# Five sublayer borders of a transformer-like block: the squares folded to one tile, and one product with ones at another place

## The chip, the cores and the metric

The kernel runs on one core of a Trainium2 chip. The metric is the device time of one execution in microseconds (us). The engines are TensorE (PE, with PEld for its weight loads), VectorE (DVE), ScalarE (ACT), GpSimd (POOL) and SyncE (SP), which issues most DMAs. Each engine takes its instructions in the order of the program; semaphores tie the engines together. Three runs of the kernel before took 1481.82, 1482.68 and 1484.03 us; the median is 1482.68.

## The reference

The input is x with 256 positions and 1024 features, all in float32. Six sublayers run one after another: a convolution mixer, forgetting attention, a short convolution mixer, a second convolution mixer, a block of three attention branches, and a feed-forward sublayer. Each has the form

```
h = x * rsqrt(mean(x*x, axis=-1) + eps) * g     # RMS norm over the 1024 features
x = x + mixer(h @ w_in ...) @ w_out
```

What matters here is the norm at the start of sublayers 2 to 6. The mean of the squares runs over 1024 features, which lie over 128 partitions and 8 tiles. A sum over tiles can be made by VectorE or by accumulation in PSUM; the sum over partitions is made by a product with a matrix of ones.

## The kernel before

x is kept transposed as `xT`, 8 tiles k=0 to 7 of 128 features by 256 positions. `sqb`, `xh` and `xl` have the same shape. Most products are made in float32 precision from three single-pass products: weights and activations are each split in a high part (`whi`, `xh`) and a low part (`wlo`, `xl`), and `wh*xh`, `wh*xl` and `wl*xh` are summed (a triple, lines 752 to 754).

Weights come by DMA into a ring of 3 units. A unit is cut in halves (mostly 8 x 128 x 128 weights). For each half ScalarE casts the high part (L371) and VectorE or GpSimd subtracts to get the low part (L380). There are 4 buffers of halves. The function `ahead(u)` says how far these splits may go when unit u of the present stage is reached: three splits beyond the last half of u. `act_ahead` and `dve_ahead` issue the splits up to there, at the place where they are called.

The border. Between two sublayers, `out_pe` makes the last output products in four groups g=0 to 3, each of which gives two tiles of x. `out_dve` (L931) adds each group to `xT` (L942, semaphore `x_done`), `out_act` (L922) and `rms_act` (L693) take squares of the new tiles into `sqb` (`rms_square`, L542, two tiles each, semaphore `sq_done`) and make `xh` from x times the gain (`raw_high`, L561), and VectorE makes `xl` (`raw_low`, L566). So TensorE starts the next sublayer with x that is not normalized yet: `proj_raw` (L742) multiplies the weights with raw x, and the result is scaled by the inverse root mean square afterwards (`raw_scale`, L736).

The sum of squares runs beside that. VectorE folds the tiles pairwise (`rms_fold`, L546): call i=0 adds tiles 2, 3 to tiles 0, 1, and call i=1 adds tiles 4, 5. TensorE then multiplies ones with tiles 0, 1, 6 and 7 of `sqb` (`rms_pe`, L715; fp32 products, two passes each, line 720 in the profile). It does so in `proj_raw`, in the first half (a=0) of the first unit (`opens`), behind k=5. ScalarE takes the root (L697), VectorE the reciprocal into `rr` (`rms_dve`, L725), and after that VectorE makes the normalized tiles in `sqb` (`norm_dve_all`, L730), from which `xh` and `xl` are made anew (L708, L712) for the later units of the sublayer. In the first unit, product k waits until `raw_low` has made tile k (`rl_done`).

There are five borders, ph=1 to 5. The first unit has two halves at ph=2 to 5. At ph=1, the forget gates of the attention, it has one half.

The order on VectorE behind the last x addition (g=3) is: `rms_fold` i=1, `raw_low` of tiles 6 and 7, `dve_ahead(u)`, and then the next stage, which begins with `rms_dve`.

Of the kernel before, what the change touches and what calls it, by code (L numbers as in the profile page):

```python
# [20 lines left out]
ALU = mybir.AluOpType  # L21
# [4 lines left out]
S = 256  # L26
TB = S // P
D = 1024
KD = D // P
# [74 lines left out]
def program(nc, t, out):  # L104
    ctx = ExitStack()
    with ctx:
        place = [(nc.sbuf_base + 31) // 32 * 32]

        def sb(name, cols, rows=P, dt=F32):

            at = place[0]
            place[0] += (4 * cols + 31) // 32 * 32
            return nc.alloc_sbuf_tensor_at(name, [rows, cols], dt, offset=at)
# [5 lines left out]
        def sem(name):  # L119
            return ctx.enter_context(nc.semaphore(name))  # L120
# [4 lines left out]
        ones = cst[:, C_ONE:C_ONE + P]  # L125
        blk64 = cst[:, C_B64:C_B64 + P]
        xT = sb("xT", KD * S)[:, :].rearrange("p (k t) -> p k t", t=S)
        sqb = sb("sqb", KD * S)[:, :].rearrange("p (k t) -> p k t", t=S)
# [67 lines left out]
        def norm_g(i, k):  # L196
            return cols[:, 8 * i + k:8 * i + k + 1]
# [43 lines left out]
        sq_done = sem("sq_done")  # L241
        ss_done = sem("ss_done")
# [9 lines left out]
        def wait(eng, s, value):  # L252
            if value > 0:
                eng.wait_ge(s, value)
# [62 lines left out]
        def hs(u):  # L317

            return range(first_half[u], first_half[u + 1] if u + 1 < len(first_half) else len(halves))

        def last(u):
            return hs(u)[-1]
# [73 lines left out]
        def take_bank(pe, g):  # L396

            if g >= 2:
                wait(pe, *groups[g - 2])
            return bank[g % 2]  # L400
# [136 lines left out]
        rms_bank = [bank[7 if ph in (0, 2) else 3 if ph == 1 else 2] for ph in range(NPH)]  # L537
# [6 lines left out]
        sq_folded = sem("sq_folded")  # L544

        def rms_fold(dve, ph, i):  # L546

            dve.wait_ge(sq_done, 4 * ph + i + 2)
            wait(dve, sq_folded, 2 * ph - 1 if i else 0)
            nc.vector.tensor_tensor(sqb[:, 0:2, :], sqb[:, 0:2, :], sqb[:, 2 * i + 2:2 * i + 4, :], ALU.add).then_inc(sq_folded, 1)  # L550

        RAW = (1, 2, 3, 4, 5)
        RESPLIT = (1, 2, 4, 5)
# [9 lines left out]
        def raw_low(dve, ph, g):  # L563
            for k in (2 * g, 2 * g + 1):
                dve.wait_ge(rh_done, KD * RAW.index(ph) + k + 1)
                nc.vector.scalar_tensor_tensor(xl[:, k, :], xT[:, k, :], norm_g(GAIN[ph], k), xh[:, k, :].bitcast(F32),  # L566
                                               ALU.mult, ALU.subtract).then_inc(rl_done, 1)
# [145 lines left out]
                                    xh[:, 2 * g:2 * g + 2, :].bitcast(F32), ALU.subtract).then_inc(xn_done, 1)  # L713

        def rms_pe(pe, ph):  # L715
            pe.wait_ge(sq_folded, 2 * ph)
            for k in (0, 1, 6, 7):
                if k == 6:
                    pe.wait_ge(sq_done, 4 * ph + k // 2 + 1)
                mm = nc.tensor.matmul(rms_bank[ph][:, 0:S], ones, sqb[:, k, :], start=(k == 0), stop=(k == 7))  # L720
            mm.then_inc(ss_done, 1)

        def rms_dve(dve, ph):
            dve.wait_ge(std_done, ph + 1)
# [17 lines left out]
        def proj_raw(pe, g, u, ph, opens=False, ends=False):  # L742

            b = f_bank if g is None else take_bank(pe, g)
            for a, h in enumerate(hs(u)):
                o = b[:, a * S:(a + 1) * S]
                split_ready(pe, h)
                wh, wl = piece(whi, h), piece(wlo, h)
                for k in range(KD):
                    if opens and a == 0:  # L750
                        pe.wait_ge(rl_done, KD * RAW.index(ph) + k + 1)
                    nc.tensor.matmul(o, wh[:, k, :], xh[:, k, :], start=(k == 0), stop=False)
                    nc.tensor.matmul(o, wh[:, k, :], xl[:, k, :], start=False, stop=False)
                    mm = nc.tensor.matmul(o, wl[:, k, :], xh[:, k, :], start=False, stop=(k == KD - 1))
                    if ends and h == last(u) and k in (1, 3, 5):
                        mm.then_inc(raw_used, 1)
                    if opens and a == 0 and k == KD - 3:
                        rms_pe(pe, ph)
                mm.then_inc(half_done, 1)

# [158 lines left out]
        def dve_ahead(dve, u):  # L919
            lo_dve_to(dve, ahead(u))  # L920
# [10 lines left out]
        def out_dve(dve, n):  # L931
            end = n["out"][-1][0]
            for kb, g, u in n["out"]:
                if kb < end or g < 3:
                    dve_ahead(dve, u)
                if kb == end:
                    if g >= 1:
                        raw_low(dve, n["ph"] + 1, g - 1)
                    if g == 2:
                        rms_fold(dve, n["ph"] + 1, 0)  # L940
                    group_done(dve, u)
                    nc.vector.tensor_tensor(xT[:, 2 * g:2 * g + 2, :], out_bank(n, g)[:, :].rearrange("p (a t) -> p a t", t=S),  # L942
                                            xT[:, 2 * g:2 * g + 2, :], ALU.add).then_inc(x_done, 1)
                    if g == 3:
                        rms_fold(dve, n["ph"] + 1, 1)
                        raw_low(dve, n["ph"] + 1, 3)
                        dve_ahead(dve, u)

        def out_act_ffn(act, n):
# [1773 lines left out]
```

## Time and profile before

| | |
|---|---|
| median of three runs | 1482.68 us |
| span of the profiled execution | 1481.5 us |
| PE busy | 1460.5 us, 99% |
| PEld busy | 1296.3 us, 88% |
| DVE busy | 1063.4 us, 72% |
| ACT busy | 849.3 us, 57% |
| POOL busy | 480.2 us, 32% |
| L720, PE, products with ones | 40 rows, 9.5 us busy, 0.377 to 0.381 us each |
| L550, DVE, folds | 10 rows, 6.8 us, 0.677 to 0.687 us each |

The span goes from the first instruction to the last. The profile gives no other time for the profiled execution; the median of the runs is 1.2 us longer than its span. Products of TensorE overlap: an ordinary triple's products start 0.12 us apart and count 0.28 us each, so it is starts that tell how fast TensorE goes. In a timeline a row is: start, duration, engine, line, operation, output and inputs, shape, count of merged instructions, and in brackets the idle time of the engine before it with what ended it.

The five borders lie at 241, 515, 746, 969 and 1291 us.

### The profile page before, as it was taken

What the parts mean: (1) busy time and instruction counts of PE and PEld (TensorE: products, weight loads), DVE (VectorE), ACT (ScalarE), POOL (GpSimd) and SP (SyncE); (2) the same over time, 40 slices, a digit from 0 to 9 for tenths busy, and PEclk for the clock granted to TensorE, in tenths of its full rate; (3) what the DMA queues carried; (4) which work ended last, traced back from release to release, by engine and by line L of the source; (5) the groups of instructions that cost most, each with busy time, mean ns of one, the idle gap of its engine ahead of it and who ended that gap; (6) DMA issues with size and microseconds to landing.
All of it is one profiled execution on the core that took longest, in us unless ns stands there. A gap on an engine that the chain in (4) does not pass through costs nothing.

```text
span 1481.5 us, 25118 instructions
## 1 busy us (share of the span) xinstructions
PE 1460.5 (99%) x9279; PEld 1296.3 (88%) x9279; DVE 1063.4 (72%) x2227; ACT 849.3 (57%) x1618; POOL 480.2 (32%) x451
## 2 busy tenths in 40 slices
PE   8999999999999999999999999999999999999999
PEld 6888899998889988888988888999887779988887
DVE  5899767555787698877599997565357777786632
ACT  4567766545566555555456777455546666556542
POOL 2777622433333200000047784054741002000033
PEclk9999999999999999999999999999999999999999
DMA  7555365666644477875644545555762224576663
GB/s 204 151 157 152 129 201 171 217 175 150 138 146 144 143 195 206 212 191 179 190 124 142 143 142 165 176 137 170 206 183 86 86 86 138 151 204 190 175 198 112
DMA packets 308110, 239.40 MB, mean 162 GB/s; under 512 B 18017, under 2 KB 286707, under 8 KB 307988
## 3 DMA queue, kind: packets, MB, share of 16 engines
q1 hardware_dynamic: 295816, 228.70, 53.1%
q10 hardware_dynamic: 12172, 9.10, 2.7%
q8 instruction: 74, 1.21, 0.4%
q14 instruction: 48, 0.39, 0.1%
HBM read 236.02 MB, written 1.75 MB: 161 GB/s over the span
## 4 chain that ended last, share of the span: by engine, by line
PE 66%; DVE 23%; issue 5%; ACT 4%; POOL 2%; DMA 1%; DVEq 0%; POOLq 0%; SPq 0%; ACTq 0%
PE bank L809 12%; DVE bank L1210 11%; PE bank L811 6%; PE bank L884 3%; PE bank L886 3%; PE bank L885 3%; PE bank L787 3%; PE bank L1738 3%; PE bank L1740 3%; PE bank L1739 3%; DVE wlo L380 3%; PE bank L2098 3%; PE bank L1365 2%; PE bank L791 1%; PE bank L906 1%
## 5 line engine op out<-in xcount | busy, mean ns | idle before, releaser
L380 POOL TENSOR_TENSOR wlo<-ring,whi 128x1024 fp32r<-128x1024 f32 x93 | 232.3, 2505 | 844.8 <-ACT whi L371 844.7
L371 ACT CAST whi<-ring 128x1024 fp32r<-128x1024 f32 x336 | 345.2, 1046 | 195.3 <-PE bank L1740 49.5
L380 DVE TENSOR_TENSOR wlo<-ring,whi 128x1024 fp32r<-128x1024 f32 (+1 forms) x243 | 298.5, 1249 | 146.1 <-ACT whi L371 145.3
L787 PE MATMUL bank<-sqb,ring 128*128 128x256 f32 x1504 | 333.3, 382 | 1.0 <-DVE sqb L666 0.8
L787 PEld LDWEIGHTS bank<-sqb,ring 128*128 128x128 f32 x1504 | 284.8, 191 | 48.3 <-issue 6.4
L809 PE MATMUL bank<-xhl,whi 128*128 128x512 f32 x768 | 271.4, 399 | 1.3 <-DVE xhl L712 1.3
L1210 DVE SCALAR_TENSOR_TENSOR bank<-scratch,convw,bank 128x256 f32<-128x256 f32 x600 | 240.4, 480 | 0.0
L1120 POOL TENSOR_TENSOR scratch<-scratch 128x256 f32<-128x256 f32 x288 | 199.8, 732 | 99.8 <-ACT scratch L1062 76.3
L811 PE MATMUL bank<-xhl,wlo 128*128 128x256 f32 x768 | 215.1, 280 | 0.0
L809 PEld LDWEIGHTS bank<-xhl,whi 128*128 128x128 f32 x768 | 144.2, 188 | 37.3 <-issue 2.0
L1062 ACT ACTIVATE scratch<-scratch,convw 128x256 f32<-128x256 f32 x320 | 146.3, 499 | 47.7 <-POOL scratch L1120 47.0
L884 PE MATMUL bank<-y_hi,whi 128*128 128x256 f32 x512 | 146.1, 285 | 1.9 <-DVE wlo L380 1.8
L811 PEld LDWEIGHTS bank<-xhl,wlo 128*128 128x128 f32 x768 | 144.9, 189 | 0.0
L885 PE MATMUL bank<-y_lo,whi 128*128 128x256 f32 x512 | 144.8, 283 | 0.0
L886 PE MATMUL bank<-y_hi,wlo 128*128 128x256 f32 x512 | 144.8, 283 | 0.0
L1738 PE MATMUL bank<-xhl,whi 128*128 128x256 f32 x384 | 110.2, 287 | 0.8 <-DVE qk L1698 0.8
L1739 PE MATMUL bank<-xhl,whi 128*128 128x256 f32 x384 | 108.6, 283 | 0.0
L1740 PE MATMUL bank<-xhl,wlo 128*128 128x256 f32 x384 | 108.6, 283 | 0.0
L884 PEld LDWEIGHTS bank<-y_hi,whi 128*128 128x128 f32 x512 | 98.2, 192 | 2.7 <-ACT whi L371 2.2
L885 PEld LDWEIGHTS bank<-y_lo,whi 128*128 128x128 f32 x512 | 98.2, 192 | 0.1
L886 PEld LDWEIGHTS bank<-y_hi,wlo 128*128 128x128 f32 x512 | 98.2, 192 | 0.0
L1413 ACT ACTIVATE scratch<-scratch,small 128x128 f32<-128x128 f32 (+1 forms) x120 | 50.9, 426 | 46.7 <-DVE small L1403 46.7
(328 smaller groups left out, 2766.6 us busy)
## 6 DMA issues: line engine op xcount, KB each, us to landing
ring<-in_a_w_in_dram SPq DMA_DIRECT2D x64, 512.0 KB, 5.1
ring<-in_b_w_in_dram SPq DMA_DIRECT2D x32, 1024.0 KB, 6.0
ring<-in_c_w_in_dram SPq DMA_DIRECT2D x64, 512.0 KB, 5.3
ring<-in_w_in_dram SPq DMA_DIRECT2D x26, 1024.0 KB, 5.4
ring<-in_w_ffn_in_dram SPq DMA_DIRECT2D x44, 512.0 KB, 5.0
ring<-in_a_w_in_dram SPq DMA_DIRECT2D x16, 1024.0 KB, 5.1
ring<-in_a_w_out_dram SPq DMA_DIRECT2D x16, 1024.0 KB, 5.4
ring<-in_w_ffn_out_dram SPq DMA_DIRECT2D x10, 1024.0 KB, 5.0
```

What stands on the lines that cost most here:

```text
L371: nc.scalar.copy(piece(whi, h)[:, :, 0:n], src).then_inc(hi_done, 1)
L380: engine.tensor_tensor(piece(wlo, h)[:, :, 0:n], src, piece(whi, h)[:, :, 0:n].bitcast(F32), ALU.subtract).then_inc(done, 1)
L787: mm = nc.tensor.matmul(o, halves[h][1][:, k, :], sqb[:, k, :], start=(k == 0), stop=(k == KD - 1))
L809: nc.tensor.matmul(o[:, :], wh[:, k, :], xhl[:, k, :, :].rearrange("p s t -> p (s t)"), start=(k == 0), stop=False, skip_group_check=True)
L811: mm = nc.tensor.matmul(o[:, 0:S], wl[:, k, :], xh[:, k, :], start=False, stop=(k == KD - 1), skip_group_check=True)
L884: nc.tensor.matmul(o, wh[:, k, :], hi[:, kk, :], start=first, stop=False, skip_group_check=True)
L885: nc.tensor.matmul(o, wh[:, k, :], lo[:, kk, :], start=False, stop=False, skip_group_check=True)
L886: mm = nc.tensor.matmul(o, wl[:, k, :], hi[:, kk, :], start=False, stop=end, skip_group_check=True)
L1120: nc.gpsimd.tensor_tensor(to, a, tmp[:, (first + i) % 4, :], ALU.add)\
L1210: ins = nc.vector.scalar_tensor_tensor(to[:, a, :], src, w, to[:, a, :], ALU.mult, ALU.add)
L1738: nc.tensor.matmul(o, wh, xh[:, k, :], start=first, stop=False, skip_group_check=True)
L1739: nc.tensor.matmul(o, wh, xl[:, k, :], start=False, stop=False, skip_group_check=True)
```

## The change

`rms_fold` has four calls instead of two: i=2 adds tiles 6, 7 to tiles 0, 1, and i=3 adds tile 1 to tile 0 (256 columns only), so that tile 0 holds the whole sum over tiles. Calls 2 and 3 stand behind `raw_low` of the last group and ahead of `dve_ahead`. `rms_pe` becomes one fp32 product with tile 0, which waits for all four folds. It is issued behind the last product of the half where the first unit has one half (ph=1), and behind k=1 of the second half elsewhere.

```diff
         def rms_fold(dve, ph, i):
-            dve.wait_ge(sq_done, 4 * ph + i + 2)
-            wait(dve, sq_folded, 2 * ph - 1 if i else 0)
-            nc.vector.tensor_tensor(sqb[:, 0:2, :], sqb[:, 0:2, :], sqb[:, 2 * i + 2:2 * i + 4, :], ALU.add).then_inc(sq_folded, 1)
+            wait(dve, sq_folded, 4 * (ph - 1) + i if i else 0)
+            if i < 3:
+                dve.wait_ge(sq_done, 4 * ph + i + 2)
+                nc.vector.tensor_tensor(sqb[:, 0:2, :], sqb[:, 0:2, :], sqb[:, 2 * i + 2:2 * i + 4, :], ALU.add).then_inc(sq_folded, 1)
+            else:
+                nc.vector.tensor_tensor(sqb[:, 0, :], sqb[:, 0, :], sqb[:, 1, :], ALU.add).then_inc(sq_folded, 1)
...
         def rms_pe(pe, ph):
-            pe.wait_ge(sq_folded, 2 * ph)
-            for k in (0, 1, 6, 7):
-                if k == 6:
-                    pe.wait_ge(sq_done, 4 * ph + k // 2 + 1)
-                mm = nc.tensor.matmul(rms_bank[ph][:, 0:S], ones, sqb[:, k, :], start=(k == 0), stop=(k == 7))
-            mm.then_inc(ss_done, 1)
+            pe.wait_ge(sq_folded, 4 * ph)
+            nc.tensor.matmul(rms_bank[ph][:, 0:S], ones, sqb[:, 0, :], start=True, stop=True).then_inc(ss_done, 1)
...
-                    if opens and a == 0 and k == KD - 3:
+                    if opens and (a, k) == ((0, KD - 1) if len(hs(u)) == 1 else (1, 1)):
                         rms_pe(pe, ph)
...
                     if g == 3:
                         rms_fold(dve, n["ph"] + 1, 1)
                         raw_low(dve, n["ph"] + 1, 3)
+                        rms_fold(dve, n["ph"] + 1, 2)
+                        rms_fold(dve, n["ph"] + 1, 3)
                         dve_ahead(dve, u)
```

## Rows read from the trace of the kernel before

**Rows 1.** Page, busy time of each engine: us, share of span, instructions.

```profile
PE 1460.5 (99%) x9279; PEld 1296.3 (88%) x9279; DVE 1063.4 (72%) x2227; ACT 849.3 (57%) x1618; POOL 480.2 (32%) x451
```

**Rows 2.** Chain that ended last, at the borders: start us, us, what.

```profile
241.12 1.73 PE bank L720 x8
...
516.16 2.27 DVE wlo L380 x2
518.62 1.76 DVE rr L725
...
745.94 1.74 PE bank L720 x8
748.28 1.76 DVE rr L725
...
969.35 1.95 DVE wlo L380 x2
971.54 1.75 DVE rr L725
...
1293.02 1.15 DVE wlo L380
```

**Rows 3.** Timeline of PE at border 3.

```profile
745.77 1.89 PE L720 MATMUL bank<-sqb,cst 128*128 128x256 f32 x8
747.32 0.47 PE L752 MATMUL bank<-xhl,whi 128*128 128x256 f32 x1
747.86 0.28 PE L752 MATMUL bank<-xhl,whi 128*128 128x256 f32 x1
748.21 0.28 PE L752 MATMUL bank<-xhl,whi 128*128 128x256 f32 x1
...
751.09 14.19 PE L787 MATMUL bank<-sqb,ring 128*128 128x256 f32 x65
```

**Rows 4.** Timeline of DVE at border 3.

```profile
744.42 0.68 DVE L550 TENSOR_TENSOR sqb<-sqb 128x512 f32<-128x512 f32 x1
745.61 0.89 DVE L566 SCALAR_TENSOR_TENSOR xhl<-xT,cols,xhl 128x256 fp32r<-128x256 f32 x2 [0.50 <-ACT xhl L561]
746.41 1.22 DVE L380 TENSOR_TENSOR wlo<-ring,whi 128x1024 fp32r<-128x1024 f32 x1
```

**Rows 5.** Timeline of ACT at border 3.

```profile
747.70 0.48 ACT L697 ACTIVATE std<-bank,small 128x256 f32<-128x256 f32 x1 [0.43 <-PE bank L720]
```

**Rows 6.** Timeline of PE at border 5, start of the second half.

```profile
1294.30 0.35 PE L752 MATMUL bank<-xhl,whi 128*128 128x256 f32 x1 [0.21 <-DVE wlo L380]
```

**Rows 7.** Timelines of DVE and PE at border 1, DVE at border 5.

```profile
240.85 0.89 DVE L566 SCALAR_TENSOR_TENSOR xhl<-xT,cols,xhl 128x256 fp32r<-128x256 f32 x2 [0.56 <-ACT xhl L561]
...
243.40 0.28 PE L1738 MATMUL bank<-xhl,whi 128*128 128x256 f32 x1
...
1295.20 1.75 DVE L725 RECIPROCAL rr<-std 128x256 f32<-128x256 f32 x1
```

**Rows 8.** Timeline of DVE behind border 2.

```profile
526.45 0.41 DVE L1925 TENSOR_TENSOR scratch<-scratch 128x256 f32<-128x256 f32 x1
526.90 0.35 DVE L1927 TENSOR_SCALAR scratch<-scratch,cols 128x256 f32<-128x256 f32 x1
```

**Rows 9.** Waits of PE behind borders 2, 4, 5: us, times, longest.

```profile
PE bank L809 <- DVE xhl L712: 0.5, 1, 0.5
PE bank L752 <- DVE scratch L1925: 0.2, 1, 0.2
...
PE bank L752 <- DVE qk L2264: 0.6, 1, 0.6
...
PE bank L809 <- DVE xhl L712: 0.9, 1, 0.9
```

**Rows 10.** Stretches (busy us of PE, PEld, DVE, ACT, POOL; PEclk; DMA) and PE's timeline.

```profile
744.00:756.00 12.00, 12.00 (x78) 11.22 (x77) 10.41 (x23) 6.01 (x10) 0.00 (x0) 1.00 0.32 88
1024.00:1028.00 4.00, 4.00 (x26) 3.94 (x25) 0.00 (x0) 0.00 (x0) 0.00 (x0) 0.57 0.61 216
...
1018.76 3.76 PE L2456 MATMUL bank<-vb,qk 128*128 128x30 f32 x32
```

## Prediction

> **What bounds the kernel now.** I read the page's busy times first [rows 1]: TensorE is busy for 99% of the span, so time is lost only where TensorE is made to wait, or won only where it gets less to do. Its 1460.5 us of 1481.5 leave 21 us of idle time in the whole run. Then I read the chain of waits around the five borders [rows 2], because a busy share says nothing of what decides there. At border 1 the chain runs through TensorE's own products (L720). At borders 2 to 5 it runs through VectorE: the reciprocal L725 that turns the root mean square into its inverse, or the last `raw_low` and the `wlo` subtraction behind it. So at four borders of five the moment at which L725 starts is on the path that sets the end, and TensorE is not. The timelines of border 3 [rows 3 to 5] show the order of events, and the waits of TensorE behind the borders [rows 9] show that nothing is spare there: TensorE already waits 0.2 us for L1925 and 0.5 for L712 at border 2, 0.6 for L2264 at border 4 and 0.9 for L712 at border 5, all of them VectorE work that stands behind L725.
>
> **What is removed.** The eight L720 rows of a border are four fp32 products of two passes each. Border 3: they start at 745.77 and the ordinary product after them at 747.32, but that one lasts 0.47 and not 0.28, and the next triple comes at 747.86 where triples stand 0.36 apart, so it counts from 747.50 [rows 3]. That is 1.73 us, 0.216 a pass, as the chain has it too (1.74) [rows 2]. One product stays: 0.43. So TensorE has 1.30 us less to do per border, 6.5 us in all. This is the most the change can give, and it does so only where TensorE finds its next work ready.
>
> **What TensorE finds in place of it.** Products k=6 and 7 of the first half need `raw_low` of the last two tiles. On border 3 those two L566 instructions start at 745.61 and end at 746.49 [rows 4]; TensorE would come to k=6 at 745.77. The four products filled exactly that wait. I call the end of this `raw_low` R: 241.74 at border 1 [rows 7], then 516.16, 746.49, 969.35 and 1293.02 [rows 2 and 4]. TensorE leaves k=7 at about R + 0.13 + 0.36, the 0.13 being the time from the end of a VectorE instruction to the product that waits for it: at border 5 the first `wlo` ends at 1293.02 + 1.15 = 1294.17 and the product starts at 1294.30 [rows 2, 6].
>
> **What VectorE gets.** Two folds are put between `raw_low(3)` and `dve_ahead`. The fold of two tiles is the operation of L550, 0.68 us, 0.60 of it before the next instruction starts [rows 4]. The fold of one tile is 128x256 with the same operands; the nearest row is L1925, 0.41, and a dependent instruction follows it 0.04 later (526.45 + 0.41 to 526.90) [rows 8]. Ends for that cost: 0.35, the one-operand L1927, and 0.68, the double size; I take 0.41, the same operation and size. With overlap the pair ends at R + 1.06, and the `wlo` behind it starts 1.05 later than before. Which half that `wlo` is decides everything: `ahead(u)` goes three splits past the last one of `u`, and the g=2 call has made one of them, so the first subtraction of the g=3 call is the second half of the first unit. Border 5 shows this: TensorE waits for it at the start of the second half [rows 6]. On border 3 it ended at 747.63 and TensorE came at 748.21 [rows 3, 4], 0.45 us to spare after the 0.13; 1.05 is more than that.
>
> So at borders 2 to 5: `wlo` ends at R + 2.19 (0.08 earlier start by overlap, 1.05, 1.22), the second half starts at R + 2.32, its k=0 and k=1 take 0.72, and the ones product starts at R + 3.04. Both waits of the product (the fold, R + 1.06) are long over; what places it is its position. The square root starts 0.42 after the start of the last pass (border 3: 745.77 + 7 x 0.216 = 747.28, L697 at 747.70) [rows 3, 5], so at R + 3.04 + 0.22 + 0.42 = R + 3.68, ends 0.48 later, and L725 starts at R + 4.22 with some 0.06 between. The subtraction that follows the first is over by then (R + 3.4), so VectorE is free.
>
> L725 start, after against before [rows 2, 7]:
> border 2: 520.38 against 518.62, +1.76
> border 3: 750.71 against 748.28, +2.43
> border 4: 973.57 against 971.54, +2.03
> border 5: 1297.24 against 1295.20, +2.04
>
> The sum is 8.26 us. The four differ because before, VectorE was still in its `wlo` subtractions at borders 2, 4 and 5 when the root was ready, which hides part of the delay, and at border 3 it stood idle.
>
> **Border 1** has a first unit of one half, and the product stands behind its k=7. It waits for the fold: 241.74 + 1.06 + 0.13 = 242.93, and leaves at 243.36. Before, the next line L1738 started at 243.40 [rows 7]. Gain of 1.30 and idle time of 1.26 cancel: -0.04. L725 is 0.7 later here, but the chain leaves TensorE nowhere near, so I count it at nothing; without that cover it costs 0.7.
>
> **Does it carry to the end?** TensorE's own delay at border 3 is 1.03: the ones product ends at R + 3.47 = 749.96, and what follows it, k=2 of the second half, stood at 748.21 + 0.72 = 748.93 [rows 3]. Borders 2 and 4 have the same shape; border 5 gets 1.4 (1296.49 against 1294.30 + 0.79) [rows 6]. That is less than VectorE's 1.8 to 2.0, and the waits say that TensorE runs into VectorE's work soon after. At border 3 the next unit reads the normalized tiles: L787 started at 751.09 without a wait [rows 3]; its first tile is now ready at 750.71 + 1.79 + 0.48 + 0.13 = 753.11, 2.0 later, and behind it comes the convolution stage, whose chain is VectorE's L1210. I take VectorE's 2.43. Between borders TensorE is full, so nothing gives the time back. The edits move no DMA issue; the queues of SyncE and GpSimd shift with the engines they wait for. No wait is added ahead of work of ScalarE except the later root: its `whi` casts behind L697 start some 2.5 us later (750.17 for the root at border 3 against 747.70), and feed subtractions that stand behind L725 anyway.
>
> Span 1481.5 - 0.04 + 8.26 = 1489.7. The profile gives the span alone for its execution; the median of the runs, 1482.68, lies 1.2 above it. Forecast: 1482.7 + 8.2 = **1490.9 us**, +0.55%.
>
> **Clock.** TensorE will stand idle for about 2.3 of the 3.0 us between k=5 and the second half at border 3 (R + 2.32 = 748.81, less the old L720 start 745.77, less 0.72 of work), alike at 2 and 4 and longer at 5. In the trace of before the granted clock has a mean of 0.57 from 1024 to 1028 us, that is the 1.2 GHz level for most of it, after 32 products of 30 columns in 3.76 us, though TensorE counts as busy there [rows 10]; around border 3 it is 1.00, 2.4 GHz, but no gap of 2 us was there. The fall took 4 x 0.43 = 1.7 us of full clock. The Trainium skill, TensorE: Matmul & The Clock Gate, section "HAM oscillation — how this bites in real kernels", says that a wait between groups of matmuls can send the engine back to half its clock, so that the next group starts cold. By that rule each of the borders could fall, a rival below.
>
> **The rivals.**
> (a) Faster. The 6.5 us of products go and their place is not filled by waits: 1482.7 - 6.5 = 1476.2. It decides where `raw_low`, both folds and the subtraction come before TensorE needs them, that is R before 745.4 and `wlo` before 748.2 on border 3. R is 746.49 [rows 4], so the rows speak against it; for it speaks only TensorE's 99%.
> (b) Only TensorE's own delay counts, and VectorE's is absorbed: 0 + 1.0 + 2.1 + 1.0 + 1.4 = 5.5, 1488.2. Speaks for it: the spare time of later stages is not all seen. Against: the waits [rows 9].
> (c) The clock falls in the new gaps: 1.7 us each, from one to four of them on top, 1492.6 to 1497.7. Part of it would lie beside VectorE's delay.
> (d) The delays of a border are given back later (21 us of idle time exist) or L725 is not delayed since the product gets ahead: about 1482.7, within 0.2%.
>
> **Chances.** Forecast 0.62, (a) 0.05, (b) 0.13, (c) 0.13, (d) 0.07. The range: the single-tile fold (0.35 to 0.68) moves every term by -0.06 to +0.27, so four terms by -0.2 to +1.1; with (b) and one fall of the clock it is 1487.2 to 1493.8. Under 0.2% (3.0 us) a measurement of this kernel can't be told from no change: faster 0.05, within 0.07, slower 0.88.
>
> **What would show it.** In the profile after: two L752 triples behind k=5 that wait for VectorE's L566, then a wait of the second half's first product for `wlo` at all of borders 2 to 5, some 1.8 us long; the second and third fold right behind L566; L697 about 2.5 us later against R than now; L725 at R + 4.2. If the second half starts at once, my reading of which half the `wlo` is was wrong. If these hold and the time is still near 1482.7, the step from L725 to the end is wrong. A granted clock of 0.5 behind a border would be (c).

## The result and the profile after

The changed kernel took 1491.53 us (median of 6 runs, 1488.48 to 1495.39) against 1483.36 us for the kernel before in the same session: ratio 1.0054, 95% interval 1.0042 to 1.0067, that is 6.2 to 9.9 us slower. Measured again beside the experiments it was 1.0045 (1.0029 to 1.0061). The forecast was 1490.9 us.

The profiled execution has a span of 1491.8 us and took 1493.62. First the page, to set against [rows 1]:

```profile
PE 1458.8 (98%) x9249; PEld 1294.8 (87%) x9249; DVE 1066.9 (72%) x2237; ACT 849.1 (57%) x1618; POOL 480.0 (32%) x451
```

TensorE has less busy time and VectorE 3.5 us more; nothing here tells of 10 us. The waits of TensorE do (us in all, times, longest):

```profile
PE bank L751 <- DVE wlo L380: 5.5, 4, 1.7
...
PE bank L751 <- DVE xhl L569: 1.9, 5, 1.0
...
PE bank L790 <- DVE xhl L715: 1.4, 1, 1.4
...
PE bank L786 <- DVE sqb L729: 0.9, 1, 0.9
PE bank L720 <- DVE sqb L553: 0.9, 2, 0.4
```

The four products had filled a stretch in which TensorE now waits: once per border for the last `raw_low` (L569), four times for the `wlo` of the next half, twice for the single-tile fold (L553). L790 lies some 30 us behind border 4; its wait comes up again below. Border 3, to be read against [rows 3 to 5], VectorE, ScalarE, TensorE:

```profile
743.93 0.88 DVE L569 SCALAR_TENSOR_TENSOR xhl<-xT,cols,xhl 128x256 fp32r<-128x256 f32 x2 [0.50 <-ACT xhl L564]
744.74 0.68 DVE L551 TENSOR_TENSOR sqb<-sqb 128x512 f32<-128x512 f32 x1
745.46 0.42 DVE L553 TENSOR_TENSOR sqb<-sqb 128x256 f32<-128x256 f32 x1
745.80 1.22 DVE L380 TENSOR_TENSOR wlo<-ring,whi 128x1024 fp32r<-128x1024 f32 x1
...
749.16 1.75 DVE L724 RECIPROCAL rr<-std 128x256 f32<-128x256 f32 x1 [1.99 <-ACT std L700]
...
748.58 0.48 ACT L700 ACTIVATE std<-bank,small 128x256 f32<-128x256 f32 x1 [2.98 <-PE bank L720]
...
744.47 0.39 PE L751 MATMUL bank<-xhl,whi 128*128 128x256 f32 x1 [0.21 <-DVE xhl L569]
747.16 0.35 PE L751 MATMUL bank<-xhl,whi 128*128 128x256 f32 x1 [1.67 <-DVE wlo L380]
747.95 0.60 PE L720 MATMUL bank<-sqb,cst 128*128 128x256 f32 x2
751.58 5.63 PE L786 MATMUL bank<-sqb,ring 128*128 128x256 f32 x25 [0.89 <-DVE sqb L729]
```

With R = 743.93 + 0.88 = 744.81, the second half starts at R + 2.35 (predicted 2.32), the ones product at R + 3.14 (3.04), the root at R + 3.77 (3.68) and the reciprocal, now L724, at R + 4.35 (4.22). ScalarE waits 2.98 us for the product and VectorE 1.99 us for the root, where [rows 5] had 0.43 on ScalarE. Border 4 is another case:

```profile
970.17 0.68 DVE L551 TENSOR_TENSOR sqb<-sqb 128x512 f32<-128x512 f32 x1
970.89 0.42 DVE L553 TENSOR_TENSOR sqb<-sqb 128x256 f32<-128x256 f32 x1
971.23 2.35 DVE L380 TENSOR_TENSOR wlo<-ring,whi 128x1024 fp32r<-128x1024 f32 x2
973.50 1.75 DVE L724 RECIPROCAL rr<-std 128x256 f32<-128x256 f32 x1
...
971.37 0.70 PE L720 MATMUL bank<-sqb,cst 128*128 128x256 f32 x2 [0.44 <-DVE sqb L553]
972.60 0.35 PE L751 MATMUL bank<-xhl,whi 128*128 128x256 f32 x1 [0.53 <-DVE wlo L380]
```

Here the product stands behind the first half and waits for the fold; L724 starts at R + 3.24, as soon as VectorE is through with two `wlo`.

**Where the 10.3 us of span are.** The table takes the starts of L725 (or its like) and the ends R of the last `raw_low` from the timelines of each kernel, in us. "Stage k" goes from L725 at border k to the next R; stage 5 goes to the end. "Slow" is half the time that the granted clock stood at 1.2 GHz in stage 4.

```
profile            L725 - R at border 1..5          stage 1   stage 2   stage 3   stage 4   stage 5   slow
before             1.66  2.46  1.79  2.19  2.19     272.8     227.9     221.1     321.5     186.2     1.7
before, second     1.66  2.46  1.79  2.19  2.19     272.8     227.9     221.1     322.9     185.9     3.4
before, third      1.66  2.46  1.79  2.19  2.19     272.8     224.8     221.1     326.0     186.2     6.8
changed            2.36  4.34  4.34  3.25  4.27     271.4     224.8     221.1     327.0     187.0     6.8
changed, second    2.36  4.92  5.43  3.25  4.28     271.4     227.9     221.1     324.7     185.9     5.1
```

Changed against before, first profiles: L725 at borders 2 to 5 is 1.88 + 2.55 + 1.06 + 2.08 = 7.6 us later, border 1 with its stage 0.7 earlier, stage 2 3.0 shorter, stage 4 5.6 longer, stage 5 0.8 longer, and 0.2 at the start: 10.4, the difference of the spans within rounding. Stages 2, 4 and 5 don't show the change itself. Stage 2 and the clock of stage 4 have both values in the kernel before too, and stage 5 is back at 185.9 in the second profile of the changed kernel.

In stage 4 the column "slow" gives 5.1 us more, which is an upper bound: by the starts of TensorE's products, 4.6 us more than before are lost in the slow stretches. Another 1.2 us is one wait of 1.4 us (L790 for L715, 0.2 us in the kernel before), behind a weight cast of ScalarE that waited 5.7 us for its DMA and not 4.5. The second profile of the same changed kernel has 0.4 us there, so it is no fixed cost of the change. Over the whole study, five of nine profiles of kernels with added folds have this longer wait and none of the other five; whether the folds make it likelier is open.

### The profile page after: what moved, and what is told of

It reads as the page before. It is cut to its first block, busy times and chain, and to the rows that moved or that the text cites. A ratio compares the mean times of both kernels' runs of the same rounds, so it can differ in the third digit from the quotient of the medians.

```text
span 1491.8 us, 25073 instructions
## 1 busy us (share of the span) xinstructions
PE 1458.8 (98%) x9249; PEld 1294.8 (87%) x9249; DVE 1066.9 (72%) x2237; ACT 849.1 (57%) x1618; POOL 480.0 (32%) x451
## 3 DMA queue, kind: packets, MB, share of 16 engines
HBM read 236.02 MB, written 1.75 MB: 159 GB/s over the span
## 4 chain that ended last, share of the span: by engine, by line
PE 68%; DVE 21%; issue 5%; ACT 4%; POOL 2%; DMA 1%; DVEq 0%; POOLq 0%; SPq 0%; ACTq 0%
PE bank L808 12%; DVE bank L1211 11%; PE bank L810 6%; PE bank L883 3%; PE bank L885 3%; PE bank L884 3%; PE bank L1739 3%; PE bank L786 3%; PE bank L1741 3%; PE bank L1740 3%; PE bank L2099 3%; DVE wlo L380 3%; PE bank L1366 2%; PE bank L790 1%; PE bank L905 1%
## 5 line engine op out<-in xcount | busy, mean ns | idle before, releaser
L808 PEld LDWEIGHTS bank<-xhl,whi 128*128 128x128 f32 x768 | 144.1, 188 | 36.8 <-issue 2.7
L1739 PEld LDWEIGHTS bank<-xhl,whi 128*128 128x128 f32 x384 | 73.5, 191 | 3.8 <-ACT whi L371 2.5
```

What stands on the lines that cost most here:

```text
L808: nc.tensor.matmul(o[:, :], wh[:, k, :], xhl[:, k, :, :].rearrange("p s t -> p (s t)"), start=(k == 0), stop=False, skip_group_check=True)
L1739: nc.tensor.matmul(o, wh, xh[:, k, :], start=first, stop=False, skip_group_check=True)
```

## The experiments

Twelve runs, each timed (except two of the repeats) against the kernel before on the same chip.

**The two kernels again** (no edit).

> The changed kernel once more, beside the others on one chip. Its profiled execution ended 10.3 us later than the one of before, and a comparison of equal ScalarE instructions puts only part of that at the borders: the granted clock was at the 1.2 GHz level for 10.2 us from 1010 us on and for 3.4 us near 1273 us, against 3.4 us in all before, and the short convolution stage between borders 2 and 3 took 3.0 us less than before. If those two belong to the change, a second profile has them again (clock lost 5 us or more behind 1010 us, short stage 3 us faster). If they are chance of an execution, the second profile differs in them, while the times of L725 against the last raw_low (R) stay at R + 4.3 at borders 2, 3 and 5 and R + 3.2 at border 4. Time: 1488 to 1495 us.

Measured: 1493.9 us, 1.0045 (1.0029 to 1.0061). (The text above puts the long slow stretch of the first profile at 1010 us; in the time of the profile it begins at 1024 us.) L724 against R was as before at borders 1, 4 and 5, but at borders 2 and 3 the clock fell just as TensorE came out of its gap. Border 2, the timeline:

```profile
517.45 0.36 PE L751 MATMUL bank<-xhl,whi 128*128 128x256 f32 x1 [1.67 <-DVE wlo L380]
518.35 1.05 PE L720 MATMUL bank<-sqb,cst 128*128 128x256 f32 x2
```

and two stretches there (columns as in [rows 10]; the clock is the third number from the end):

```profile
514.00:518.00 4.00, 2.12 (x16) 1.74 (x15) 3.75 (x6) 1.87 (x3) 0.00 (x0) 1.00 0.00 0
518.00:522.00 4.00, 4.00 (x21) 3.82 (x20) 2.45 (x5) 2.35 (x3) 0.00 (x0) 0.57 0.84 235
```

TensorE was busy for 2.12 of 4 us, then had a mean clock of 0.57; the product that took 0.60 at border 3 of the first profile took 1.05. L724 came at R + 4.92 there and R + 5.43 at border 3. So rival (c) happens, in one of two profiles and at two of its borders, and costs 0.6 to 1.1 us each on the path to L724.

> The kernel before once more, with a profile of its own. In the six profiles so far the short convolution stage (L725 at border 2 to the last raw_low of border 3) took either 227.9 us or 224.8 us and nothing between, with products of the wide projections 0.353 us a pair apart in the one case and 0.347 in the other; the changed kernel showed both. If that is chance of an execution, this profile may show 224.8 where the first one of before had 227.9, with R + 1.8 to R + 2.5 for L725 as in the first. The stretch at 1.2 GHz behind 1018 to 1024 us was 3.4 us here at first, and 6.8 to 10.2 in all other kernels: if it is chance too, this profile can have 6.8 or more.

Measured: 1483.18 us, ratio 1.0 (0.9984 to 1.0016), the single runs from 1479.86 to 1489.58. Stage 2 was 227.9 again, the slow stretch 6.8 us long and not 3.4.

> A third profile of the kernel before, for the pace of the short stage alone. Two profiles of it had 227.9 us both times. If the pace is chance of an execution, as the two profiles of the changed kernel say (224.8 and 227.9), it may be 224.8 here; if it goes with the kernel, it is 227.9 again.

Measured: stage 2 224.8 us, with the clock slow for 10.2 us from 1017 us on and for 3.4 us near 1266 us. So a profile of the kernel before can have both of what I had seen in the changed one. It follows that neither belongs to the change, and that one profile of each kernel can't be subtracted as a whole, only border by border.

**The order on VectorE.** Edit, in the changed kernel:

```diff
                         raw_low(dve, n["ph"] + 1, 3)
+                        if n["ph"] + 1 in (2, 3, 5):
+                            lo_dve_to(dve, last(u) + 2)
                         rms_fold(dve, n["ph"] + 1, 2)
                         rms_fold(dve, n["ph"] + 1, 3)
```

> Only the place of one wlo subtraction differs from the changed kernel: at borders 2, 3 and 5 the low part of the first unit's second half comes ahead of the two new folds. Theory (the subtraction behind the folds holds TensorE back, the product's place holds the root back): second half starts at R + 1.27 and not R + 2.4, the folds end at R + 2.2, the ones product starts at R + 2.33, L725 at R + 3.5 and not R + 4.3; 0.8 us less at each of three borders, 2.4 less than the changed kernel, near 1489. Rival (clock and chance make the difference): no change beyond noise against the changed kernel. Rival (only TensorE's own delay counts): -0.7 at each border, 2.2 less.

Measured: 1487.55 us, 1.0017 (1.0005 to 1.0028) of before. Border 3, with R = 747.60:

```profile
747.52 1.22 DVE L380 TENSOR_TENSOR wlo<-ring,whi 128x1024 fp32r<-128x1024 f32 x1
748.65 0.69 DVE L551 TENSOR_TENSOR sqb<-sqb 128x512 f32<-128x512 f32 x1
...
751.17 1.75 DVE L724 RECIPROCAL rr<-std 128x256 f32<-128x256 f32 x1 [1.21 <-ACT std L700]
...
748.88 0.36 PE L751 MATMUL bank<-xhl,whi 128*128 128x256 f32 x1 [0.61 <-DVE wlo L380]
749.86 0.70 PE L720 MATMUL bank<-sqb,cst 128*128 128x256 f32 x2
```

The second half starts at R + 1.28 and L724 at R + 3.57, as expected. The gap ahead of the second half shrinks from 1.67 to 0.61. The time fell by more than the 2.4 us of the borders, by some 4 us as the ratios stand; the intervals allow 2.4. That the smaller gaps lose the clock less often fits (its timed runs had a mean clock of 0.998, the changed kernel's 0.995), but it is argued, not shown.

**The place of the product alone, in the changed kernel.** Edit:

```diff
-                    if opens and (a, k) == ((0, KD - 1) if len(hs(u)) == 1 else (1, 1)):
+                    if opens and (a, k) == (0, KD - 1):
```

> Only the place of the ones product differs from the changed kernel: behind the first half (k=7) at all borders, as the changed kernel has it at borders 1 and 4 already. Theory: the product starts at R + 1.1 (it waits for the last fold), ends before the wlo lets the second half start at R + 2.4, so TensorE loses nothing by it; L725 then starts when VectorE is free: R + 3.45 at border 2, R + 2.8 at border 3, R + 3.24 at border 5 in place of R + 4.3. That is 0.9 + 1.5 + 1.0 = 3.4 us less than the changed kernel, near 1488, and still 4 more than before. Rival (the place is harmless, the folds alone cost): the same time as the changed kernel.

Measured: 1486.93 us, 1.0013 (1.0000 to 1.0026). Border 3, R = 742.24:

```profile
743.22 1.22 DVE L380 TENSOR_TENSOR wlo<-ring,whi 128x1024 fp32r<-128x1024 f32 x1
744.67 1.75 DVE L724 RECIPROCAL rr<-std 128x256 f32<-128x256 f32 x1
...
743.36 0.70 PE L720 MATMUL bank<-sqb,cst 128*128 128x256 f32 x2 [0.44 <-DVE sqb L553]
744.59 0.35 PE L751 MATMUL bank<-xhl,whi 128*128 128x256 f32 x1 [0.53 <-DVE wlo L380]
```

The product fits in the wait for `wlo`: the second half starts at R + 2.35 with it as without it, and L724 at R + 2.43 and not R + 4.35. The late place is pure loss: 0.82 + 1.92 + 1.02 = 3.8 us by the borders, 4.7 us as the two ratios stand, of some 7. L724 at border 3 came 0.4 earlier than I expected (R + 2.8), and the "4 more than before" (1.0027) lies just outside the interval; the borders with stage 1 leave 3.1 us against before, 1.0021.

**The place alone, in the kernel before.** Edit: the same condition as the change has, with two folds and four products as before. (So four products stand at the late place, where the change has one.)

```diff
-                    if opens and a == 0 and k == KD - 3:
+                    if opens and (a, k) == ((0, KD - 1) if len(hs(u)) == 1 else (1, 1)):
```

> The kernel before with its two folds and four products with ones, but these issued where the changed kernel issues its one (behind k=1 of the second half at borders 2, 3 and 5, behind k=7 at borders 1 and 4). Theory: no fold delays wlo, the second half starts at R + 1.27, the products at R + 2.0, the root's input is ready at R + 3.9, L725 starts at R + 4.5 at borders 2, 3, 5 (against 2.5, 1.8, 2.2 before) and R + 3.0 at border 4 (2.2 before): 2.0 + 2.7 + 2.3 + 0.8 = 7.8 us later, about as slow as the changed kernel although nothing is added to VectorE. Rival (the folds on VectorE are the price, the place is free): no change against before. With the clock falling in the gap ahead of the second half in some executions, if the clock rival holds; the gap is only 0.8 us here, so it should not.

Measured: 1491.47 us, 1.0049 (1.0032 to 1.0067). L725 at R + 4.57, 4.58, 2.95 and 4.51 at borders 2 to 5, 8.0 us later in all than before. Border 3:

```profile
748.82 0.36 PE L752 MATMUL bank<-xhl,whi 128*128 128x256 f32 x1 [0.61 <-DVE wlo L380]
749.61 1.89 PE L720 MATMUL bank<-sqb,cst 128*128 128x256 f32 x8
...
752.12 1.75 DVE L725 RECIPROCAL rr<-std 128x256 f32<-128x256 f32 x1 [3.29 <-ACT std L697]
```

The late place costs as much as the whole change, with nothing added to VectorE.

**The folds alone, in the kernel before.** Two additions of the same sizes at the same place, whose results nobody reads:

```diff
                         raw_low(dve, n["ph"] + 1, 3)
+                        nc.vector.tensor_tensor(sqb[:, 4:6, :], sqb[:, 4:6, :], sqb[:, 2:4, :], ALU.add).then_inc(idle_done, 1)
+                        dve.wait_ge(idle_done, 2 * n["ph"] + 1)
+                        nc.vector.tensor_tensor(sqb[:, 4, :], sqb[:, 4, :], sqb[:, 5, :], ALU.add).then_inc(idle_done, 1)
                         dve_ahead(dve, u)
```

> The kernel before, with two additions of the sizes of the new folds (two tiles, then one) at the place of the new folds, whose results nobody reads; TensorE's instructions are those of before, four products behind k=5. Theory: the root is ready at R + 1.7 as before, but VectorE comes to L725 1.05 us later at each of borders 2 to 5 (1.0 to 1.05 each), TensorE's second half waits for wlo until R + 2.4, 0.6 us or more: +4.1 us in all, 1487.5. Rival (VectorE's delay is absorbed, TensorE's counts): +0.6 at three borders, +1.1 at border 5, 2.3 in all at most. Rival (neither): no change against before.

Measured: 1488.01 us, 1.0014 (1.0004 to 1.0023). Border 3, with R = 742.20:

```profile
744.59 1.75 DVE L726 RECIPROCAL rr<-std 128x256 f32<-128x256 f32 x1
```

L725, here L726, is 1.06, 0.60, 1.06 and 1.06 us later against R at borders 2 to 5, and 0.7 us come back in stage 1: 3.1 us, 1.0021, inside the interval; my 4.1 lies outside it. The two costs, 3.8 for the folds and 8.0 for four products at the late place, don't add: the change has 7.6 with both. At borders 2, 3 and 5 the folds start the second half 1.07 us later than with the place alone (R + 2.35 for R + 1.28), but the three products that are gone bring the root back by 3 x 0.43 = 1.30, and so L724 comes at R + 4.34 for R + 4.58. At border 4 VectorE's queue sets it: R + 3.25 in every kernel that has the folds behind `raw_low`, wherever the product stands.

> The kernel before with two added VectorE additions whose results nobody reads, once more, for the pace of the short stage alone. Its times came out 2.6 us above those of before where its borders give 3.1 to 3.8, with more of the clock lost than in before (5.1 us against 1.7 and 3.4); its short stage was 3.0 us shorter (224.8). If that pace goes with this kernel, it is 224.8 again and explains the shortfall; if it is 227.9, the shortfall is chance or has another cause.

Measured: stage 2 at 224.8 us a second time. With the kernel before at 227.9, 227.9 and 224.8 this doesn't decide whether the added instructions make the shorter value likelier; it stays open.

**The last step alone, from L725 to the end.** Edit, in the kernel before:

```diff
         def rms_dve(dve, ph):
             dve.wait_ge(std_done, ph + 1)
+            if ph > 1:
+                chain(dve, nc.vector.reciprocal(rr[:, 0:S], std[:, 0:S]))
             nc.vector.reciprocal(rr[:, 0:S], std[:, 0:S]).then_inc(rr_done, 1)
```

> The kernel before with the reciprocal L725 made twice in a row at borders 2 to 5 (the second result replaces the first), which puts 1.8 us on VectorE behind the root and touches nothing else: no product, no fold, no wlo of the first unit moves. It asks for the last step alone, from L725 to the end. Theory: what stands behind L725 carries the delay to the end one to one, 4 x 1.8 = 7.2 us, 1.0048. Rival (absorbed: only TensorE's own delay counts): the time of before, within 0.1%. Both change by up to 3 us with the pace of the short stage and by some us with the clock.

Measured: 1491.28 us, 1.0052 (1.0035 to 1.0068), 7.7 us against 7.2 expected: time added there reaches the end. TensorE takes it up one unit later, behind border 2 in the form

```profile
528.82 0.39 PE L754 MATMUL bank<-xhl,whi 128*128 128x256 f32 x1 [2.04 <-DVE scratch L1927]
```

where the kernel before waits 0.2 us [rows 9]. Again a gap of 2 us is followed by a lower clock, 0.57 in the mean:

```profile
529.00:533.00 4.00, 4.00 (x22) 4.00 (x23) 3.89 (x6) 0.00 (x0) 0.00 (x0) 0.57 0.07 15
```

**Fewer products without a late fold.** One new fold (tiles 6, 7) ahead of `raw_low`, two products behind k=5:

```diff
                         rms_fold(dve, n["ph"] + 1, 1)
+                        rms_fold(dve, n["ph"] + 1, 2)
                         raw_low(dve, n["ph"] + 1, 3)
...
-            pe.wait_ge(sq_folded, 2 * ph)
-            for k in (0, 1, 6, 7):
+            pe.wait_ge(sq_folded, 3 * ph)
+            for k in (0, 1):
```

> An attempt at a faster kernel: the fold of tiles 6 and 7 stands ahead of the last raw_low, where VectorE waits 0.5 us for ScalarE anyway, the fold to a single tile is left out, and two products (four passes) are issued behind k=5 as in the kernel before. Theory: raw_low ends 0.25 us later, the products start 0.24 us later than the four did but take 0.86 less, so TensorE leaves them 0.6 us earlier; the second half is then held by wlo, 0.25 later than before, and starts 0.2 us earlier than before at border 3; L725 0.6 us earlier at border 3 and within 0.2 of before at the others, where VectorE's two wlo stand ahead of it. Sum: -0.5 to +0.5 us, no change that can be measured against before, and 8 us less than the changed kernel. Rival (the removed products are the gain): -0.86 x 5 = 4.3 us less than before.

Measured: 1482.97 us, 0.9994 (0.9979 to 1.001). 4.3 us less (0.9971) lies outside. L725 is at R + 1.32 at border 3 and R + 2.46 and 2.19 at the others:

```profile
738.36 1.48 DVE L550 TENSOR_TENSOR sqb<-sqb 128x512 f32<-128x512 f32 x2
739.76 0.87 DVE L566 SCALAR_TENSOR_TENSOR xhl<-xT,cols,xhl 128x256 fp32r<-128x256 f32 x2
...
739.90 1.13 PE L718 MATMUL bank<-sqb,cst 128*128 128x256 f32 x4
741.92 0.35 PE L750 MATMUL bank<-xhl,whi 128*128 128x256 f32 x1 [0.18 <-DVE wlo L380]
```

Half the products gone, and the second half waits for `wlo` (R + 1.29, where it started at R + 1.72 before): TensorE's products weren't what the border took.

**L725 itself, or VectorE's queue.** The kernel above with one more edit:

```diff
                         raw_low(dve, n["ph"] + 1, 3)
-                        dve_ahead(dve, u)
+                        lo_dve_to(dve, last(u) + 2)
```

> The two-product kernel (one new fold ahead of raw_low, products behind k=5) with one more edit: behind the last raw_low only the wlo of the first unit's second half is made, and the next one follows behind the reciprocal L725. L725 then starts at about R + 1.2 at borders 2, 4 and 5, where it was R + 2.46, 2.19, 2.19. Theory A (the start of L725 itself decides): 1.3 + 1.0 + 1.0 = 3.3 us less than the two-product kernel. Theory B (VectorE's queue as a whole decides: the subtraction that was ahead of L725 now stands ahead of the scaling behind it, and the sum of work up to there is the same): the same time as the two-product kernel within 0.5 us, that is 0.998 to 1.0 of before. I hold B for likelier, as VectorE has no idle time between raw_low and the scaling at these borders.

Measured: 1486.81 us, 1.0007 (0.9989 to 1.0024). L725 was at R + 1.32, 1.32, 1.10 and 1.10 at borders 2 to 5, and no time was won. At borders 2 and 5 it came 1.1 us earlier than in the kernel above, and TensorE was held up as much as there (table below). At border 3 it had not moved, so that border says nothing. Borders 1 and 4 got worse, by 2.0 and 1.5 us: there the first unit has one half, the new order leaves behind L725 a `wlo` that TensorE comes to need, and it waits 1.7 and 1.3 us for it. Border 2:

```profile
518.51 1.75 DVE L723 RECIPROCAL rr<-std 128x256 f32<-128x256 f32 x1
520.30 3.50 DVE L380 TENSOR_TENSOR wlo<-ring,whi 128x1024 fp32r<-128x1024 f32 x3
523.71 0.68 DVE L734 TENSOR_TENSOR scratch<-bank,rr 128x512 f32<-128x512 f32 x1
```

The 1.1 us that L723 is earlier are spent on the third `wlo` ahead of the scaling L734. Theory A falls: what counts is when VectorE is through with its queue up to the scaling and the normalized tiles. Theory B's "within 0.5 us" failed at borders 1 and 4 of the trace; the interval of the times doesn't exclude it. The start of L725 measures that only where the order behind it is left alone, as in the change.

**All four folds early, one product behind k=5.** Edit, in the changed kernel: folds 2 and 3 ahead of `raw_low`, the old condition for the product, and the `wlo` order of the kernel above.

> What the change is after, at another place: all four folds ahead of the last raw_low, one product with ones behind k=5 of the first half, and the wlo order of the kernel above. Theory: the two folds take 1.05 us of VectorE, 0.5 of it in its wait for ScalarE, so raw_low ends 0.65 us later than before; TensorE waits for the fold and then for raw_low, the second half starts at wlo, 0.65 later than that was, 0.2 later than TensorE's start before (748.2 at border 3); what stands behind L725 comes 0.65 later at borders 2 to 5 than before: +2.6 us, 1.0018 of before, and 5 us less than the changed kernel. Rival (fewer products win once the folds are early): 6.5 us less than before, 0.996.

Measured: 1488.56 us, 1.0019 (1.0007 to 1.0032), the expected number, but not from the expected parts: TensorE was held up by 0.73, 0.27 and 0.58 us at borders 2, 3 and 5, and by 1.4 and 1.7 at borders 1 and 4, where the `wlo` order of the kernel above does it. Border 3:

```profile
745.75 0.69 DVE L551 TENSOR_TENSOR sqb<-sqb 128x512 f32<-128x512 f32 x1 [0.17 <-ACT sqb L542]
...
746.82 0.88 DVE L569 SCALAR_TENSOR_TENSOR xhl<-xT,cols,xhl 128x256 fp32r<-128x256 f32 x2
```

Against the kernel above, which has the same order and two products, the borders take 1.3 us more. So the single product is not worth its fold even in the better place. No version here beats the kernel before by more than can be measured.

**What each border cost TensorE.** I took a product of TensorE just ahead of each border and one behind it, at 235 and 262, 510 and 530, 740 and 772.5, 965 and 985, 1285 and 1325 us of the kernel before, and the same products in each other trace. The table has how much further apart they are than before, in us.

```
kernel                               border 1      2      3      4      5
changed                                 -0.02   1.89   2.56   1.07   2.11
changed, second (clock fell at 2, 3)    -0.02   2.47   3.65   1.08   1.94
wlo ahead of the folds                  -0.03   1.12   1.79   1.08   1.34
product behind k=7                      -0.02   1.07   0.64   1.07   1.07
place alone                              0.57   2.12   2.79   0.77   2.16
folds alone                              0.00   1.07   0.61   1.08   1.08
root twice (clock fell at 2, 5)          0.00   3.29   1.79   1.75   2.91
two products                            -0.53   0.20  -0.26   0.20   0.21
two products, root earlier               1.43   0.21  -0.25   1.70   0.28
one product early                        1.42   0.73   0.27   1.71   0.58
```

In the first six rows, clock aside, TensorE's delay at borders 2 to 5 is that of L725 within 0.2 us: what is added ahead of L725 is carried one to one. In the last three rows a fold stands ahead of `raw_low`, and R itself comes later. In the kernel with the root made twice, the 1.75 us of the second reciprocal stand alone at borders 3 and 4, and 1.5 and 1.2 us of clock lie on top at borders 2 and 5; so its 7.7 us hold some clock too.

## Why the prediction was right or wrong

**Right.** What bounds the border (VectorE, not TensorE); that most of the four products' time was hidden in waits; which half the `wlo` behind the folds is; the cost of the folds (0.42 measured for the single tile, 0.41 taken); and the chain R + 2.32, 3.04, 3.68, 4.22, which came out as R + 2.35, 3.14, 3.77, 4.35. L725 was 1.88, 2.55 and 2.08 later at borders 2, 3 and 5, against 1.76, 2.43 and 2.04. They are 0.12, 0.12 and 0.04 short: k=0 and k=1 took 0.79 and not 0.72, as the first product behind a wait costs more than the spacing of dense products that I used, and the other steps took some 0.05 more.

**Read wrongly.** "The four products filled exactly that wait" is too much: at border 3 the second half started at R + 1.72 with them and starts at R + 1.28 where they are away, so 1.3 of their 1.73 us were hidden, part behind `raw_low` and part behind `wlo`. And [rows 2] show no L725 at border 5: the chain goes there from `wlo` to TensorE. That its delay counts at border 5 too was shown by the runs alone (1.08 us for 1.06 with the folds alone). [Rows 4] don't show the 0.60 us; the pair of folds ended at R + 1.07 for the R + 1.06 of the sum.

**The step that L725's delay reaches the end** held: border by border TensorE was late by what L725 was late, and the doubled reciprocal brought 7.7 us for 7.2. The waits of TensorE [rows 9] said so beforehand. The rank of L725 in it was too narrow, as the kernel with the earlier root shows: it is VectorE's queue.

**Wrong: border 4.** The term of 2.03 measured 1.06. I took the first unit there to have two halves, and the description of the kernel ahead of the prediction says the same; both are wrong. The unit (`plan_mixers`) loads two segments of 64 columns, 128 in all, which is one half, so the product stood behind k=7, waited 0.44 us for the fold, and L724 started when VectorE was free. I had carried the pattern of borders 2 and 3 over and had not read the unit's width.

**Wrong: border 1 with its stage.** I had -0.04 for it, with TensorE's gain and wait cancelling. That part was right: TensorE's next line starts at 243.40 before and 243.37 after. But stage 1 ended 0.7 earlier against R. The gain arises 180 us later in the attention loop, where VectorE's small instructions meet GpSimd's `wlo`. Before, VectorE and then GpSimd:

```profile
426.48 2.92 DVE L1526 SCALAR_TENSOR_TENSOR scratch<-wide,small,cst 128x128 f32<-128x128 f32 x2
...
426.44 2.41 POOL L380 TENSOR_TENSOR wlo<-ring,whi 128x1024 fp32r<-128x1024 f32 x1 [4.59 <-ACT whi L371]
```

After, VectorE, where L1527 is the L1526 of before:

```profile
426.22 0.74 DVE L1527 SCALAR_TENSOR_TENSOR scratch<-wide,small,cst 128x128 f32<-128x128 f32 x2
427.78 1.48 DVE L1404 TENSOR_SCALAR small<-small 128x2 f32<-128x2 f32 x1
```

The pair of instructions in that row takes 2.92 us where it meets GpSimd's and 0.74 where it starts some 0.3 us ahead of it (GpSimd's own start after is 426.54); there the small instructions of L1404, begun behind it, are beside it instead. So it goes with the order of start which instruction is stretched. All nine profiles of kernels with added folds have the second pattern, with GpSimd's instruction behind the pair, and 0.6 us less for TensorE in this stage; the other five (the kernel before, the place alone, the root twice) have the first pattern and no gain. So it comes with VectorE's added work, not with the products. Where the shift of 0.3 us itself comes from was not followed up.

**The sum.** 8.2 us predicted; by the borders it is 7.6 - 0.7 = 6.9 us, 0.0047, inside both intervals. That the median came within 0.7 us of the forecast owes something to chance: the borders are 1.3 us short of my sum, and the executions with a clock fallen behind a border, which the sum doesn't hold, are longer. How often it fell in the timed runs is not known. The runs of the changed kernel had a mean granted clock of 0.996 and 0.995 in the two sessions, 30 of the kernel before 0.997; each 0.001 is 1.5 us of TensorE's clock.

**The rivals.** (a), the products as gain, is refuted by the two-product kernel. (b), TensorE's own delay alone (5.5 us), is refuted by the doubled reciprocal, which leaves TensorE's first unit alone and costs 7.7, some 7 without the clock. (c) happened, in one of two profiles. The case for it was the sentence of the Trainium skill, TensorE: Matmul & The Clock Gate, section "HAM oscillation — how this bites in real kernels", that a wait between groups of matmuls can send the engine back to half its clock; the stretch 518 to 522 us of the second profile, at a mean of 0.57, agrees with it. But the first profile of the same kernel, with the same gap of 1.67 us, kept 2.4 GHz at all five borders, so it is not certain to fall. (d), time given back later, happened in small, the 0.7 us of stage 1; what looked like it in stage 2 is a thing of the single execution.

## What to carry to other kernels

Before work is taken off the busiest engine, look at what it would wait for without it: here 1.3 of the 1.7 us of the four products stood in waits, and taking three away gave TensorE idle time and no faster kernel. An instruction whose result starts a chain on other engines belongs at the earliest place where its input is ready; "where it stalls least" is the wrong rule when the next wait comes anyway, as the product behind k=7 cost TensorE nothing and brought the root 0.8 to 1.9 us forward. And where an addition on a helper engine stands ahead of the operand that the bound engine needs next, its cost is the helper's time, not the product's.

## What the runs showed of the hardware

**Two paces of TensorE.** In the short convolution stage TensorE runs pairs of a 512-column and a 256-column product without a wait, and goes at one of two rhythms for the whole stage. The kernel before, first profile:

```profile
599.66 0.40 PE L809 MATMUL bank<-xhl,whi 128*128 128x512 f32 x1
...
601.43 0.40 PE L809 MATMUL bank<-xhl,whi 128*128 128x512 f32 x1
```

and third profile:

```profile
599.85 0.40 PE L809 MATMUL bank<-xhl,whi 128*128 128x512 f32 x1
...
601.24 0.40 PE L809 MATMUL bank<-xhl,whi 128*128 128x512 f32 x1
```

Five pairs in 1.77 us, 0.354 each, against four in 1.39, 0.348 each. Over the stage it is 227.9 against 224.8 us, at a granted clock of 2.4 GHz in both. Both values occur in the same kernel; what chooses between them was not found.

**The clock behind narrow products.** In the attention stage, behind 32 products of 30 columns, the clock fell in every profile of this study, but stayed at 1.2 GHz for 3.4, 6.8 or 10.2 us. In the first profile of the changed kernel, against [rows 10]:

```profile
1022.00:1036.00 14.00, 14.00 (x97) 13.88 (x97) 0.00 (x0) 1.07 (x2) 2.35 (x1) 0.63 0.33 107
```

That is 5.2 us lost, against 1.7. The three profiles of the kernel before differ by 3.0 us through the first effect and by up to 4.6 through the second. Its single runs spread from 1478.6 to 1489.8 us, more than both together; what else is in it was not found. So differences of 2 to 3 us could only be read from the borders' own rows here.
